# Hybrid decoder block: the keys' part of a head's delta rule made in the second half of the preceding head

## What was changed

The keys' part of the delta rule (turning and squaring the keys, their norms, the decay rows, the triangle) leaves slots 0 to 8 of its own head and is done for head h + 1 in slots 32 to 41 of head h; it counts on semaphores of its own. For this the keys are projected ahead of the values, and the triangle's product takes the keys `nk` in place of the copy `ck`. The block inversion goes from slots 12 to 14 to slots 2 to 4, the levels start in slot 12 instead of 18, and a head has 44 slots instead of 50. The parts of the projections are dealt out anew, 2 in each of slots 0 to 17. SyncE issues the triangle's transfers ahead of the load of the attention's values, and those of the inverse ahead of the load of the attention's keys. In the prologue the products for the decay tables are done two a part, during the first half of the values.

```diff
-SOLVE_SLOT = 12
-LEVEL_SLOT = SOLVE_SLOT + 6
+SOLVE_SLOT = 2
+LEVEL_SLOT = 12
 CHUNK_SLOT = LEVEL_SLOT + 2 * (LEVELS - FIRST_LEVEL)
...
-DN_V, DN_K, SB_V, SB_K = range(4)
+DN_K, DN_V, SB_V, SB_K = range(4)
...
-    return (frame(SB_K) + frame(DN_V) + frame(DN_K)
+    return (frame(SB_K) + frame(DN_K) + frame(DN_V)
             + [(DN_Q, None, None), (DN_G, None, None), (SB_Q, None, None)] + frame(SB_V))
...
-PARTS_IN_SLOT = [4, 3, 4, 1, 1, 1, 0, 1, 0, 2, 2, 2,
-                 1, 2, 2, 2, 2, 2, 2, 2, 2, 2, 2, 0,
-                 1, 1, 1, 1, 1, 1, 1, 1, 1, 1, 1, 1, 1, 1, 1, 1, 1, 1, 1, 1, 1, 1, 1, 1, 1, 0]
+PARTS_IN_SLOT = [2, 2, 2, 2, 2, 2, 2, 2, 2, 2, 2, 2,
+                 2, 2, 2, 2, 2, 2,
+                 1, 1, 1, 1, 1, 1, 1, 1, 1, 1, 1, 1, 1, 1, 1, 2, 2, 1, 2, 1, 2, 1, 2, 1, 2, 0]
+TURN_SLOT = 32
+ROWS_SLOT = TURN_SLOT + 4
...
+        def pe_early(pe, h, t):
+            turn, as_rows = pe_turns(pe)
+            if t == TURN_SLOT:
                 pe.wait_ge(silus, step(h, SILUS, "k1"))
                 if h:
                     pe.wait_ge(attn_vec, step(h - 1, A_DVE, "ht"))
                     pe.wait_ge(attn_act, step(h - 1, A_ACT, "o"))
                 for i in (0, 1):
-                    turn(i, side_bank[i], nk)
+                    turn(i, side_bank[i], nk, early_products)
+            if t == ROWS_SLOT:
+                pe.wait_ge(early_vec, step(h, E_DVE, "gk"))
+                pe.wait_ge(own_read, OWN_UNITS * (h + 1))
+                for i in (0, 1):
+                    as_rows(z_pair[i], rows[:, 1, :], range(4 * i, 4 * i + 4), early_products)
+            if t == ROWS_SLOT + 3:
+                for i in (0, 1):
+                    pe.wait_ge(early_vec, step(h, E_DVE, f"D{i}"))
+                    for q in range(4):
+                        mm = pe.matmul(z_pair[i][:, chunk(q)], nk[:, chunk(4 * i + q)], nk[:, chunk(4 * i + q)],
+                                       start=True, stop=True)
+                    mm.then_inc(early_products, 1)
...
+        def act_early(act, h, t):
+            if t == TURN_SLOT:
+                act.wait_ge(early_products, step(h, E_PE, "k1"))
+                for n in range(TB):
+                    last = act.activation(X[:, chunk(n)], side_bank[n // 4][:, chunk(n % 4)], ACT.Square,
+                                          accum_out=sums[:, 1, n:n + 1])
+                last.then_inc(early_act, 1)
+                act.wait_ge(early_act, step(h, E_ACT, "sqk"))
+                act.activation(logs[:, 1, :], sums[:, 1, :], ACT.Ln, bias=eps[:, :]).then_inc(early_act, 1)
+            if t == TURN_SLOT + 1:
+                act.wait_ge(early_act, step(h, E_ACT, "lnk"))
+                act.activation(inv[:, :], logs[:, 1, :], ACT.Exp, scale=-0.5).then_inc(early_act, 1)
+            if t == ROWS_SLOT + 3:
+                act.wait_ge(early_vec, step(h, E_DVE, "D1"))
+                act.activation(dec, dec, ACT.Exp, scale=-1.0).then_inc(early_act, 1)
...
+        def vec_early(v, h, t):
...
+            for i in (0, 1):
+                if t == ROWS_SLOT + 1 + i:
+                    v.wait_ge(early_products, step(h, E_PE, f"gk{i}"))
...
                     for q in range(4):
                         n = 4 * i + q
                         last = v.scalar_tensor_tensor(out=dec[:, chunk(n)], in0=z_pair[i][:, chunk(q)],
                                                       scalar=rows[:, 2, n:n + 1], in1=pos_mask[:, :],
                                                       op0=ALU.subtract, op1=ALU.max)
+                    last.then_inc(early_vec, 1)
+                if t == ROWS_SLOT + 4 + i:
+                    v.wait_ge(early_act, step(h, E_ACT, "eD"))
+                    v.wait_ge(early_products, step(h, E_PE, f"kk{i}"))
+                    for q in range(4):
+                        n = 4 * i + q
+                        last = v.scalar_tensor_tensor(out=dec[:, chunk(n)], in0=z_pair[i][:, chunk(q)],
+                                                      scalar=tab[:, h, BETA, n:n + 1],
+                                                      in1=dec[:, chunk(n)], op0=ALU.mult, op1=ALU.mult)
+                    last.then_inc(early_vec, 1)
...
+        def pool_early(pool, h, t):
+            if t == TURN_SLOT + 1:
+                pool.wait_ge(early_products, step(h, E_PE, "k1"))
+                pool.memset(Ys[(FIRST_LEVEL - 1) % 2], 0.0).then_inc(early_pool, 1)
...
-            AB_TURN = HALF_DONE[DN_K, 1] + 2
-            SUMS_SLOT = AB_TURN + 6
+            AB_TURN = HALF_DONE[DN_V, 0] + 2
+            SUMS_SLOT = AB_TURN + 5
...
                     for h in range(HEADS):
                         if h:
+                            load_unit(sp, unit(h, DN_K))
                             load_unit(sp, unit(h, DN_V))
-                            load_unit(sp, unit(h, DN_K))
                             for u in range(OWN_UNITS):
                                 load_own(sp, own_unit(h, u))
+                        if h:
+                            triangle_to_rows(sp, h - 1)
                         load_unit(sp, unit(h, SB_V))
                         if h:
-                            triangle_to_rows(sp, h - 1)
+                            inverse_to_columns(sp, h - 1)
                         load_unit(sp, unit(h, SB_K))
-                        if h:
-                            inverse_to_columns(sp, h - 1)
...
+                        if t == TURN_SLOT:
+                            pe.wait_ge(tab_dve, TAB_DVE["nbeg"])
+                            pe.wait_ge(tab_act, TAB_ACT["beta"])
+                        pe_early(pe, 0, t)
                     for h in range(HEADS):
                         for t in range(first_slots(h)):
                             pe_attn(pe, h, t)
                             pe_delta(pe, h, t)
+                            if h < HEADS - 1:
+                                pe_early(pe, h + 1, t)
                             pe_project(pe, h + 1, t, n1_hi, n1_lo)
```

More of the change, by code:

```diff
@@ L76 @@
 CONV_START = {(u, half): HALF_DONE[u, half] + 1 for u in (DN_V, DN_K) for half in (0, 1)}
-Q_CONV = max(OWN_DONE[DN_Q] + 1, CONV_START[DN_K, 1] + DN_TAPS)
+Q_CONV = max(OWN_DONE[DN_Q] + 1, CONV_START[DN_V, 1] + DN_TAPS)
 SIZES = (2, 4, 8)
 def delta_steps():
[L85 to L89, removed]
+    pe = ["q", "gq", "v0", "v1", "qk"]
+    act = ["ck", "kd0", "kd1", "sqq", "lnq", "eg", "eT", "vb0", "vb1"]
+    dve = ["gq", "T", "at", "cq"]
+    pool = [f"C{level}" for level in range(FIRST_LEVEL, LEVELS)]
     for level in range(FIRST_LEVEL, LEVELS):
@@ L104 @@
 D_PE, D_ACT, D_DVE, D_POOL = delta_steps()
+E_PE = numbered(["k0", "k1", "gk0", "gk1", "kk0", "kk1"])
+E_ACT = numbered(["sqk", "lnk", "rk", "eD"])
+E_DVE = numbered(["gk", "gc", "nb", "D0", "D1", "L0", "L1", "pairs"]
+                 + [f"{name}{size}" for size in SIZES for name in ("am", "as", "bm", "bs")])
+E_POOL = numbered(["zeros", "blank", "ones"])
 SCANS = 4
@@ L111 @@
 TAB_ACT = numbered(["whigh", "exp", "ea", "ln", "eg", "egl", "eglast", "beta"])
-SILUS = numbered(["v0", "v1", "k0", "k1", "q", "g"])
-CONVS = numbered([f"{name}{j}" for name in ("v0", "v1", "k0", "k1") for j in range(DN_TAPS)])
+SILUS = numbered(["k0", "k1", "v0", "v1", "q", "g"])
+CONVS = numbered([f"{name}{j}" for name in ("k0", "k1", "v0", "v1") for j in range(DN_TAPS)])
 def step(h, table, name):
@@ L335, in act_project @@
                     act.wait_ge(conv_taps, step(h, CONVS, f"{name}{half}3"))
-                    if h or u == DN_K or half:
+                    if h or u == DN_V or half:
                         act.wait_ge(silus, silus_before(h, name, half))
@@ L353, in silus_before @@
         def silus_before(h, name, half):
-            if name == "k":
-                return step(h, SILUS, f"v{half}")
-            return step(h - 1, SILUS, f"k{half}") if h else 0
+            if name == "v":
+                return step(h, SILUS, f"k{half}")
+            return step(h - 1, SILUS, f"v{half}") if h else 0
         def normed(v, dst, products, width, signal):
@@ L379, in vec_project @@
                               conv_taps)
-                    if half == 0 and (h or u == DN_K):
-                        v.wait_ge(conv_taps, step(h, CONVS, "v13") if u == DN_K else step(h - 1, CONVS, "k13"))
+                    if half == 0 and (h or u == DN_V):
+                        v.wait_ge(conv_taps, step(h, CONVS, "k13") if u == DN_V else step(h - 1, CONVS, "v13"))
                     dst = pre[:, DN_TAPS - 1 + half * HALF:DN_TAPS - 1 + (half + 1) * HALF]
@@ L496, in pe_delta @@
                 tr.then_inc(delta_products, 1)
[L497 to L501, removed]
             if t == 5:
                 pe.wait_ge(delta_vec, step(h, D_DVE, "gq"))
-                as_rows(dbank[1], rows[:, 0, :], (TB - 2, TB - 1))
+                as_rows(dbank[1], rows[:, 0, :], (TB - 2, TB - 1), delta_products)
             if t == 6:
@@ L507, in pe_delta @@
                     pe.wait_ge(delta_act, step(h, D_ACT, f"kd{i}"))
```

(104 more changed lines are left out.)

66 lines of the change are left out of this document (38 added, 28 removed).

## The program it belongs to

```python
n1 = rmsnorm(x, norm1_w); h = n1 @ w_in                     # one combined projection
dn_qkv, dn_a, dn_b, dn_gate, sb_qkv, gate_logits = jnp.split(h, SPLIT_IDX, axis=-1)
dq, dk, dv = jnp.split(silu(causal_dwconv(dn_qkv, dn_conv_w)), 3, axis=-1)   # q, k l2-normed
beta = sigmoid(dn_b); g = -exp(dn_A_log) * softplus(dn_a + dn_dt_bias)
# gated_delta_rule, per head and chunk:
g = jnp.cumsum(g, axis=-1)
decay = jnp.where(lower, jnp.exp(g[..., :, None] - g[..., None, :]), 0.0)
L = jnp.where(strict, jnp.einsum('bhncd,bhnsd->bhncs', k_beta, k) * decay, 0.0)
rhs = jnp.concatenate([v_beta, k_beta * jnp.exp(g)[..., None]], axis=-1)
sol = lax.linalg.triangular_solve(L, rhs, left_side=True, lower=True, unit_diagonal=True)
# then a scan over the chunks: v_new = u - w S; o = q e^g S + a_qk v_new; S = S e^g_last + k'^T v_new
o_dn = rmsnorm(o_dn, dn_norm_w) * silu(dn_gate)
o_sb = stick_breaking_attention(sq, sk, sv)
x = x + (sigmoid(gA) * (o_dn @ P_A) + sigmoid(gB) * (o_sb @ P_B)) @ W_out
x = x + W_down( silu(conv3(n2 @ W_up)_gate) * conv3(n2 @ W_up)_up )     # then a final rmsnorm
```

## Baseline

| | |
|---|---|
| time, median of 3 runs | 952.53 us (946.54 to 958.1) |
| the profiled execution | 947.49 us, span of its slowest core 945.7 us |
| spans of the cores | 933.5 to 945.7 us, granted clock 0.953 to 0.964 |
| busy, share of the span | TensorE 840.2 us (89%), VectorE 515.1 (54%), ScalarE 362.7 (38%), GpSimd 267.5 (28%) |
| chain that ended last | TensorE 69%, VectorE 13%, DMA 9%, SyncE's queue 5%, issue 2%, ScalarE 1% |
| a middle head, 226 to 310 us | TensorE 73.07 us of 84, VectorE 44.00, ScalarE 33.89, GpSimd 22.14, clock 0.94 |
| from 740 us on (end of the last head, tail) | TensorE 194.94 us of 205, clock 0.99 |

### Its profile

The page is one execution under the profiler, slowest core; times in us unless marked ns, Lnnn a source line. Parts: engine busy times, 40 slices in busy tenths (PEclk is TensorE's granted clock), DMA queues, the critical chain, the costliest instruction groups (busy, mean ns, idle before and its releaser), DMA issues.

```text
span 945.7 us, 14239 instructions; the slowest of 8 cores (933.5 to 945.7 us)
## 1 busy us (share of the span) xinstructions
PE 840.2 (89%) x5424; PEld 704.8 (75%) x5424; DVE 515.1 (54%) x1142; ACT 362.7 (38%) x863; POOL 267.5 (28%) x230
## 2 busy tenths in 40 slices
PE   6899699959995998699699969997994999999997
PEld 4577578847884787578578857875784889999996
DVE  6283575348336724573575357356733322288886
ACT  7127142714262344336142723443371321133233
POOL 4442232305032312231232313122301100055563
PEclk9999889979997999799889979998998999999999
DMA  8313103010311211130102111110203847879992
GB/s 249 112 26 109 33 24 90 25 32 24 90 33 33 59 53 42 28 90 23 33 24 90 26 32 55 58 51 6 68 1 70 279 156 233 296 247 328 322 308 115
DMA packets 41555, 93.93 MB, mean 99 GB/s; under 512 B 21776, under 2 KB 24080, under 8 KB 35728
## 3 DMA queue, kind: packets, MB, share of 16 engines
q1 hardware_dynamic: 41488, 93.02, 32.2%
HBM read 91.43 MB, written 1.57 MB: 98 GB/s over the span
## 4 chain that ended last, share of the span: by engine, by line
PE 69%; DVE 13%; DMA 9%; SPq 5%; issue 2%; ACT 1%; DVEq 0%; ACTq 0%
PE psum L322 26%; PE psum L1462 12%; PE psum L287 6%; PE psum L1474 3%; SPq L685 3%; PE psum L544 3%; SPq L698 2%; DVE scratch L662 2%; DMA scratch<-blocks_in 2%; DMA scratch<-blocks_out 2%; PE psum L549 2%; PE psum L535 2%; PE psum L538 2%; DVE scratch L743 2%; DMA blocks_in<-scratch 2%
## 5 line engine op out<-in xcount | busy, mean ns | idle before, releaser
L322 PE MATMUL psum<-n_hi,w_hi 128*128 128x512 f32 x512 | 231.9, 453 | 13.1 <-DVE n_lo L1252 8.9
L322 PE MATMUL psum<-n_lo,w_hi 128*128 128x512 f32 x512 | 205.9, 402 | 0.0
L322 PE MATMUL psum<-n_hi,w_lo 128*128 128x512 f32 x512 | 205.4, 401 | 0.0
L322 PEld LDWEIGHTS psum<-n_hi,w_hi 128*128 128x128 f32 x512 | 99.7, 195 | 30.7 <-issue 13.8
L322 PEld LDWEIGHTS psum<-n_hi,w_lo 128*128 128x128 f32 x512 | 98.3, 192 | 24.1
L322 PEld LDWEIGHTS psum<-n_lo,w_hi 128*128 128x128 f32 x512 | 99.8, 195 | 15.0 <-issue 2.6
L267 POOL TENSOR_TENSOR w_lo<-w_raw,w_hi 128x1024 fp32r<-128x1024 f32 x31 | 76.0, 2453 | 81.7 <-ACT w_hi L261 81.7
L287 PE MATMUL psum<-n_own,wo 128*128 128x130 f32 (+1 forms) x640 | 83.7, 282 | 6.7 <-PEq L978 5.7
L287 PEld LDWEIGHTS psum<-n_own,wo 128*128 128x128 f32 x640 | 78.7, 196 | 7.9 <-issue 6.1
L1462 PEld LDWEIGHTS psum<-scratch,ring 128*128 128x128 f32 x704 | 81.8, 190 | 2.0 <-issue 0.5
L1462 PE MATMUL psum<-scratch,ring 128*128 128x130 f32 x704 | 82.2, 274 | 0.3 <-DVE scratch L1608 0.3
(11 more groups left out here) (258 smaller groups left out, 1520.9 us busy)
## 6 DMA issues: line engine op xcount, KB each, us to landing
ring<-w_tail SPq DMA_DIRECT2D x45, 1024.0 KB, 7.0
wo<-w_own SPq DMA_DIRECT2D x40, 512.0 KB, 6.3
w_raw<-w_frame SPq DMA_DIRECT2D x32, 512.0 KB, 3.9
scratch<-x_t SPq DMA_DIRECT2D x16, 256.0 KB, 8.7
blocks_out<-scratch SPq DMA_DIRECT2D x64, 8.0 KB, 1.5
scratch<-blocks_in SPq DMA_DIRECT2D x64, 8.0 KB, 2.0
x_own<-x_t SPq DMA_DIRECT2D x1, 520.0 KB, 13.3
scratch<-blocks_out SPq DMA_DIRECT2D x8, 64.0 KB, 2.2
```

The source lines that it names most:

```text
L322: mm = pe.matmul(gemm_bank[half], w[U % 2][:, k, :], a[:, k, halves(half)], start=(k == 0 and j == 0), stop=(k == KB - 1 and j == 2))
```

## Timing with the edit

Change in run time: -4.4%.

The changed kernel takes 908.99 us, median of 4 runs (907.17 to 911.84), against 950.73 us for the kernel before (946.54 to 958.1, 4 runs): a ratio of 0.9556, 95% interval 0.9489 to 0.9622. The profiled execution took 907.17 us, spans 899.7 to 905.4 us, granted clock 0.985 to 0.989.

What follows compares the result with a forecast made beforehand. TensorE was taken as the bound, waiting almost only for inverted blocks from DRAM at the first level. 952.5 - 69.5 - 15 (clock) + 8 + 8 + 5 = 889 us; predicted 888 us, range 870 to 912 us.

Steps and rivals of the forecast that it cites:

- ceiling of about 85 us: TensorE at the inversion's first level: most the change can gain, 69.5 us of DRAM wait plus 15 us of lowered clock.
- 15 us of lowered clock: Behind the first-level wait: granted clock at half (0.50, then 0.77) loses some 1.8 us a head, 15 us in all.
- three terms given back: Added against the gain: 8 us of remaining wait, 8 us of new short waits, 5 us of longer prologue.
- The wait left over for the blocks: TensorE at the first level: chain just about covered, not amply, so 1 us left per head, 8 us.
- chain of 23 us: Triangle's end to first level: 23 us, against 18 us of whole projection parts plus an estimated 5 us more work.
- the new short waits: ScalarE's squares, Ln and two exponentials, VectorE's 16 triangle operations among the recurrence's work: perhaps 1 us a head, 8 us.
- The prologue: Before the first head: its decay tables are needed about ten slots earlier, making the prologue some 5 us longer.
- The way to the other side: Slots 32 to 41: triangle's chain blocks VectorE and ScalarE, DRAM wait returns whole, 985 us; slower by over 1%: 0.03.

## Afterwards

### Why the time fell by 42 us and not by 64 us

**The main cause** of the gain is that TensorE no longer waits for the inverted diagonal blocks to come back from DRAM. That wait fell from 69.5 us over the eight heads to 1.3 us. The old order with the two DRAM trips left out took 882.5 us where the kernel before took 968.5, so the trips had cost 86 us (on the first chip's scale, by the ratio 0.9129, 83 us). The changed order with them left out took 920.8 us where the changed kernel took 928.2 on another, almost equal chip, so they cost 6 to 7 us now. The early keys and triangle matter through the lead they give the blocks: with the inversion alone put four slots later the kernel took 960.3 us (0.9923 of the kernel before, the changed kernel 0.9579), with the denser schedule still there.

The prediction had TensorE bound by this one wait, a ceiling of about 85 us for its removal (69.5 us and 15 us of lowered clock), three terms given back, and 889 us in sum. The time was 909 us, inside the range of 870 to 912 us but 3 us from its end. Point by point:

- **The ceiling was right**: 83 to 86 us by the order before without trips. In the six middle heads the clock rose from 0.94 to 1.00 and TensorE's busy time fell by 10.0 us, 1.7 us a head where the prediction had 1.8.
- **The wait left over for the blocks, put at 8 us, was 1.3 us.** The prediction had 23 us of TensorE's work over a chain of 23 us, from the triangle's end to the first level. The chain took 25.1 us and was covered but for 0.3 us in the head shown. It has little to spare: four slots less and the wait was back with 18.4 us.
- **The step that failed: the new short waits, put at 8 us, were 27.4 us.** For the state update 14.2, for the query's decay rows 9.5, for the copy of the new values 3.7 us. They are of the new order and not of the transfers: with the trips left out they were still 14.3, 7.1 and 3.7 us, and the old order without trips had none of them. VectorE and ScalarE were named rightly, but not what stood in their queues. The prediction had put ahead of the recurrence's steps the keys' Ln and exponentials on ScalarE and the 16 triangle operations on VectorE. Only the smallest of the three waits is of that kind: in each head one copy of the new values stands behind the keys' exponential and its table load (244.15 and 244.27 us in the changed kernel), and TensorE waits 0.5 us. The other two, 23.7 us, come from instructions that no term of the prediction named; both places are in the timeline of the changed kernel.

ScalarE between the norm of one head and the query's rows of the next:

```profile
261.26 1.04 ACT L608 ACTIVATE ck<-nk 128x1024 f32<-128x1024 f32 x1
...
262.21 2.15 ACT L608 ACTIVATE scratch<-psum,tab 128x128 f32<-128x128 f32 x8
...
264.89 1.28 ACT L608 ACT_TABLE_LOAD   x1
...
266.19 0.29 ACT L608 ACTIVATE logs<-sums,eps_q 128x2 f32<-128x2 f32 x1
...
266.94 0.43 PE L490 MATMUL psum<-identf,rows 128*128 128x128 f32 x2 [1.35 <-DVE rows L725]
```

The keys' copies, 3.2 us, now stand ahead of the query's squares, and a table load behind these. VectorE's stretched inversion steps stand ahead of the rows too, but they are not what holds them: with seven eighths of GpSimd's weight splits left out and its first masks moved, VectorE stood idle 2.02 us for ScalarE's logarithm and the wait was still 8.7 us. With the query's norm put ahead of the keys' copies on ScalarE, and its rows ahead of the inversion on VectorE, that wait was gone; the kernel took 924.6 us instead of 928.2, and not 9 us less, since 5.9 us of waiting for the attention's keys behind the inversion came up.

VectorE in the slots of the first state updates, in the changed kernel:

```profile
213.91 2.83 POOL L277 TENSOR_TENSOR w_lo<-w_raw,w_hi 128x1024 fp32r<-128x1024 f32 x1
...
215.79 1.49 DVE L310 SCALAR_TENSOR_TENSOR nk<-pre,cwt,nk 128x512 f32<-128x512 f32 x1
...
218.84 0.49 PE L567 MATMUL psum<-S,ck 128*128 128x128 f32 x2 [0.80 <-DVE S L807]
...
219.64 3.22 DVE L928 TENSOR_TENSOR_SCAN scratch<-scratch 128x256 f32<-128x256 f32 x2
...
222.78 0.72 DVE L304 SCALAR_TENSOR_TENSOR nv<-psum,cwt,rstd_rows 128x512 f32<-128x512 f32 x1
...
223.42 0.67 DVE L399 TENSOR_TENSOR pre<-psum,rstd_rows 128x512 f32<-128x512 f32 x1
224.02 0.33 DVE L807 SCALAR_TENSOR_TENSOR S<-S,tab,psum 128x128 f32<-128x128 f32 x1
...
224.41 0.49 PE L567 MATMUL psum<-S,ck 128*128 128x128 f32 x2 [1.25 <-DVE S L807]
```

And in the kernel before:

```profile
226.13 0.74 DVE L300 SCALAR_TENSOR_TENSOR nk<-pre,cwt,nk 128x512 f32<-128x512 f32 x1
...
229.22 3.22 DVE L897 TENSOR_TENSOR_SCAN scratch<-scratch 128x256 f32<-128x256 f32 x2
...
232.37 0.32 DVE L779 SCALAR_TENSOR_TENSOR S<-S,tab,psum 128x128 f32<-128x128 f32 x1
...
232.74 0.49 PE L549 MATMUL psum<-S,ck 128*128 128x128 f32 x2
```

The attention's scans and the keys' taps stood among the first state updates in the kernel before too, the scans with the same 3.22 us, and TensorE did not wait. Two things are new. Ahead of the first update one tap of the keys takes 1.49 us instead of 0.74, beside GpSimd's split of the weights, and TensorE waits 0.80 us. With seven eighths of these splits left out this wait went (14.3 to 8.8 us in all). Ahead of the second update VectorE first reads the values' first half out of the accumulator (their first tap and the plain copy, 1.3 us), and TensorE waits 1.25 us. The likely reason is the new dealing of the parts: 36 projection parts instead of 42 stand ahead of the recurrence, so the half that is complete after 40 parts is now read in the midst of it. No run tested this one: it is read from the two timelines.

- **The prologue, put at 5 us more for the earlier decay tables, was about 8.** TensorE waits 6.6 us for the decay tables' sums where it had waited 1.0 us for their next step, and behind the wait the clock is at half: 18 matmuls from 68.53 to 75.17 us take 6.6 us instead of the 4.2 us of the full clock. Twice the tables' products to a part brought them no earlier to VectorE, which was behind with its taps: it read the second half of the sums at 66.82 us, in the kernel before at 64.06 us.

```profile
67.54 1.06 PE L1186 MATMUL psum<-identf,scratch 32*128 32x32 f32 x8 [6.57 <-DVE scratch L1345]
```

```profile
66.00:70.00 4.00, 2.46 (x12) 2.11 (x13) 3.86 (x9) 1.59 (x2) 1.27 (x1) 0.50 0.24 93
70.00:74.00 4.00, 4.00 (x11) 3.13 (x10) 1.34 (x4) 3.65 (x6) 0.00 (x0) 0.50 0.00 0
```

- **Not in the sum at all**: in the last head the merge gates' weights arrive late, 3.9 us of waits instead of 1.1. That their products now come in fewer slots may be the cause; it is not shown, and the old order without trips, on another chip, waited 2.7 us for them.

The account of the two profiled executions: 68.2 us of waits are gone. Against them stand 27.4 us (short waits), 5.6 (tables), 2.8 (gates' weights) and 2.3 us (the input's low halves, whose wait lies between 8.9 and 11.2 us in runs of whatever order). With 2.2 us of smaller waits also gone, TensorE is idle 32.3 us less, and its busy time is 8.0 us less. Together 40.3 us, 945.7 to 905.4. The sum of the prediction had 63.5 us. The short waits make 19.4 us of the difference and the clock 7; the wait left over gives 6.7 back. Over the whole span the clock gave 8 and not 15 us: it is lowered behind the new long wait of the prologue, and it is 0.95 about that for the gates' weights, where it was 1.00.

The way to the other side that the prediction gave, that the triangle's chain holds up the recurrence at every step and the wait returns whole, did not come about: TensorE waits at three of the recurrence's steps in a head.

What stays open: whether the order before could be given the lead without its price. The old order without trips bounds it at 882.5 us, where the kernel before takes 968.5.

### What to carry to other kernels

In this kernel a wait for a round trip was worth its idle time and the lowered clock behind it, and it could be hidden by starting the trip earlier, in the preceding iteration. Leaving the trip out of both orders, old and new, measures separately what it cost, what of it is hidden, and what the new order costs by itself (here 86, about 80 and 38 us). Before sizing the last term, write down the queue of each in-order engine for the slots into which the work goes, with table loads, in the old order and in the new: what stands newly ahead of the one short instruction that the pacing engine waits for counts, not the engine's busy share, nor what stood there before without a wait.

### What the hardware showed that had not been expected

Some VectorE instructions lasted as long as the GpSimd instruction beside them, whatever their own size. In the changed kernel a 64x8 product that took 0.17 us in the kernel before took up to 2.29 us (median of its eight 1.51 us). In the head shown it ended at 263.86 us, when GpSimd's subtraction ended (261.44 + 2.40 = 263.84); the next two, 0.26 us together when alone, took 2.20 us beside the masks:

```profile
261.44 2.40 POOL L277 TENSOR_TENSOR w_lo<-w_raw,w_hi 128x1024 fp32r<-128x1024 f32 x1 [6.88 <-ACT w_hi L271]
...
263.80 2.27 POOL L837 TENSOR_TENSOR scratch<-scratch,level_mask 128x512 f32<-128x512 f32 x2
263.90 2.20 DVE L679 TENSOR_TENSOR scratch<-scratch 64x16 f32<-64x16 f32 x2
...
266.35 0.26 DVE L679 TENSOR_TENSOR scratch<-scratch 64x16 f32<-64x16 f32 x2
```

The Trainium skill gives the rule for the two engines in "SBUF — State Buffer", section "Who interferes with whom": a VectorE instruction with two SBUF inputs contends with a GpSimd instruction that reads SBUF, and one in a two-port mode with any, the loser blocking fully. The trace agrees: two scans, of a kind that takes 0.68 and 0.74 us alone, took 3.22 us together beside GpSimd's products, while a product of the accumulator and one tile took 0.67 us beside GpSimd and 0.68 us alone.

Moving ScalarE's Ln and exponentials between the convolution's sigmoids brought 39 more table loads, 1.283 us each, 50 of its 53 us of added busy time. TensorE's waits show little of that: 3.7 us for the copies behind them. And with the inversion four slots later a wait of TensorE of 2.91 us was followed by a clock of 0.60 in a window of 4 us behind it, one of 2.36 us on another core by 0.62, and one of 2.50 us by 1.00, while waits of up to 1.3 us in the changed kernel's middle heads left it at 1.00.
